# Modulation rows spread by TensorE, and two rows of expert 1's weights held in dead scratch

## What was changed

The spread of the modulation rows becomes products on TensorE: a column of the identity, repeated, picks one row of `mod`, and the result lies on 128 partitions in PSUM. VectorE reads the scale and shift rows there; ScalarE copies the gate rows to SBUF. The twelve transfers that repeated rows on partitions go. The first four w_gu rows of expert 0 are loaded one by one as each slot of the modulation's weights comes free, ahead of the store of the states; the others follow in two parts during the projection. Rows 2 and 3 of expert 1 are loaded into eight pieces of scratch that the trunk no longer needs (`spare`), so the first loads during the experts have an order of their own (`load_first`), and expert 1 takes its rows in the order 2, 3, 0, 1, 4 to 7. Expert 29 (E - 3) is loaded in four parts, as expert 30 was before. VectorE starts on the first half of an expert's product (`glu`) when that half is done, not when both are. Expert 1's rows, in `pe_pair`, and the waits on their semaphores follow; only the core of the diff is shown.

```diff
...
         gtb = view(r_hT, "p (n d) -> p n d", n=4)
-        at_a2 = top_ra + 1024
-        a2b = view(front[:, at_a2:at_a2 + 2048], "p (n d) -> p n d", n=4)
-        b2b = view(r_rk, "p (n d) -> p n d", n=4)
         mixn = view(r_a, "p (g d) -> p g d", g=G)
...
         wgu = view(ring[:, 0:16384], "p (k n) -> p k n", k=KC)
+        spare = (((r_mod[:, 0:512], r_mod[:, 512:1024]), (r_u[:, 0:512], r_u[:, 512:1024])),
+                 ((r_S, r_mid[:, 392:904]), (r_kk[:, 512:1024], r_S0)))
         at_L, at_ra = top_L + 2048, top_ra + 1024
...
                     .then_inc(in_ada[c % 4], 16)
+            sp.wait_ge(s["ex"], Q)
+            sp.dma_start(x1, x_in.rearrange("(g p) d -> p g d", p=P)).then_inc(s["in_x1"], 16)
+            sp.wait_ge(s["prep"], Q)
+            for k in range(4):
+                sp.wait_ge(s["ada_acc"], 13 + k)
+                load_gu_part(sp, 0, k, 0, 16, 1)
             sp.wait_ge(s["st_ev"], 2 * Q)
...
                 sp.dma_start(out.rearrange("(q h) i j -> (h i) q j", h=2), stS[:, d]).then_inc(s["stored"], 16)
-            sp.wait_ge(s["ex"], Q)
-            sp.dma_start(x1, x_in.rearrange("(g p) d -> p g d", p=P)).then_inc(s["in_x1"], 16)
-            sp.wait_ge(s["prep"], Q)
-            sp.wait_ge(s["ada_acc"], 16)
-            load_gu(sp, 0, 0)
             sp.wait_ge(s["st_mm"], Q)
-            sp.wait_ge(s["a2b"], 64)
             for hf in range(2):
                 load_dn(sp, 0, 0, hf)
+            def load_spare(k, r, hf):
+                sp.dma_start(spare[k - 2][r][hf], gu_src(1, k, k + 1)[:, 0, r * F + hf * 512:r * F + hf * 512 + 512])\
+                    .then_inc(in_gu[3 + k], 16)
             sp.wait_ge(s["gn_out"], Q)
             load_dn(sp, 1, 1, 0)
+            sp.wait_ge(s["stored"], 32)
+            load_spare(3, 0, 0)
+            load_spare(3, 0, 1)
+            sp.wait_ge(s["b2b"], 1)
+            load_gu_part(sp, 0, 4, 1, 32)
             sp.wait_ge(s["mix_mm"], 2 * G)
-            load_gu(sp, 0, 1)
+            load_gu_part(sp, 0, 6, 1, 32)
+            sp.wait_ge(s["mod_out"], 64)
+            sp.wait_ge(s["b2b"], 2)
+            for hf in range(2):
+                load_spare(2, 0, hf)
+            sp.wait_ge(s["x1_ss"], 4)
+            for hf in range(2):
+                load_spare(2, 1, hf)
             sp.wait_ge(s["logits"], 2 * G)
             load_dn(sp, 1, 1, 1)
+            load_spare(3, 1, 0)
+            sp.wait_ge(s["selm"], 2)
+            load_spare(3, 1, 1)
             def next_gu(before, e):
...
                     load_dn(sp, e, q, hf)
-            def load_pairs(base):
-                for k0, rows in ((0, 1), (1, 1), (2, 2), (4, 2), (6, 2)):
-                    sp.wait_ge(s["gu_used"], base * KC + (k0 + rows))
-                    load_gu_part(sp, 1, k0, k0 // 4, 16 * rows, rows)
-                with sp.Fori(0, AHEAD) as i:
+            def load_first():
+                for k0 in range(2):
+                    sp.wait_ge(s["gu_used"], k0 + 1)
+                    load_gu_part(sp, 1, k0, 0, 32, 1)
+                sp.wait_ge(s["gu_used"], 4)
+                load_gu_part(sp, 2, 2, 7, 64)
+                for k0 in (4, 6):
+                    sp.wait_ge(s["gu_used"], k0 + 2)
+                    load_gu_part(sp, 1, k0, 1, 32)
+                next_dn(0, 2, 0)
+                sp.wait_ge(s["gu_used"], KC + 4)
+                load_gu_part(sp, 2, 0, 0, 64)
+                sp.wait_ge(s["gu_used"], 2 * KC)
+                load_gu(sp, 2, 1)
+                next_dn(1, 3, 1)
+                next_gu(2, 3)
+            def load_pairs(base, first=False):
+                if first:
+                    load_first()
+                else:
+                    for k0, rows in ((0, 1), (1, 1), (2, 2), (4, 2), (6, 2)):
+                        sp.wait_ge(s["gu_used"], base * KC + (k0 + rows))
+                        load_gu_part(sp, 1, k0, k0 // 4, 16 * rows, rows)
+                with sp.Fori(int(first), AHEAD) as i:
                     next_dn(base + i * 2, i * 2 + 2, 0)
...
                 next_dn(base + AHEAD * 2 + 1, AHEAD * 2 + 3, 1)
-                with sp.Fori(AHEAD + 2, E // 2 - 1) as i:
+                with sp.Fori(AHEAD + 2, E // 2 - 2) as i:
                     next_gu(base + i * 2 - 1, i * 2)
...
                     next_dn(base + i * 2 - 1, i * 2 + 1, 1)
-                for e, parts in ((E - 2, ((0, 0, 2), (2, 2, 2), (1, 4, 2), (3, 6, 2))),
+                next_gu(base + E - 5, E - 4)
+                next_dn(base + E - 6, E - 4, 0)
+                for e, parts in ((E - 3, ((0, 0, 2), (2, 2, 2), (1, 4, 2), (3, 6, 2))),
+                                 (E - 2, ((0, 0, 2), (2, 2, 2), (1, 4, 2), (3, 6, 2))),
                                  (E - 1, ((0, 0, 2), (2, 2, 2), (1, 4, 2), (3, 6, 1), (4, 7, 1)))):
...
                         load_gu_part(sp, e, k0, at, 32 if at > 1 else 64, rows)
-                    if e == E - 2:
-                        next_dn(base + (E - 4), E - 2, 0)
-                next_dn(base + (E - 3), E - 1, 1)
-            load_pairs(0)
+                    next_dn(base + e - 2, e, e % 2)
+            load_pairs(0, first=True)
             sp.wait_ge(s["flag"], 1)
...
                     pe.wait_ge(s["xt_ready"], n * 2 + 2)
-                for k in range(KC):
+                for k in (2, 3, 0, 1, 4, 5, 6, 7) if first and q == 1 else range(KC):
+                    in_spare = first and q == 1 and k in (2, 3)
                     if k % 4 == 0:
                         pe.wait_ge(in_gu[k // 4], arrived)
-                    if last_pair and k in (2, 6):
-                        pe.wait_ge(in_gu[2 if k == 2 else 3], turn * 64 + (32 * q + 48))
+                    if in_spare:
+                        pe.wait_ge(in_gu[3 + k], 80)
+                    if first and q == 1 and k == 4:
+                        pe.wait_ge(in_gu[7], 80)
+                    if q in late and k in (2, 6):
+                        pe.wait_ge(in_gu[2 if k == 2 else 3], turn * 96 + (32 * (2 * last_pair + q) + 16))
                     if last_pair and k == 7 and q == 1:
...
                         for hf in range(2):
-                            last = pe.matmul(ps[r][64 * hf:64 * hf + 64, :], xT[:, k, S * q:S * q + S],
-                                             wgu[:, k, r * F + hf * 512:r * F + hf * 512 + 512],
+                            rows = spare[k - 2][r][hf] if in_spare else wgu[:, k, r * F + hf * 512:r * F + hf * 512 + 512]
+                            last = pe.matmul(ps[r][64 * hf:64 * hf + 64, :], xT[:, k, S * q:S * q + S], rows,
                                              start=False, stop=(k == KC - 1))
+                            if (k, r, hf) == (KC - 1, 0, 1):
+                                last.then_inc(s["glu_mm"], 1)
                     last.then_inc(s["gu_used"], 1)
...
                 last.then_inc(s["st_mm"], 1)
+            def spread(b, j0, banks, groups=range(G)):
+                for g in groups:
+                    for c in range(2):
+                        rows = slice(32 * (j0 + c), 32 * (j0 + c) + 32)
+                        row = 32 * (j0 + c) + g
+                        last = pe.matmul(ps[banks + 2 * g + c], ident[rows, row:row + 1].broadcast_to([32, P]), mod[rows, b, :],
+                                         start=True, stop=True)
+                return last
             norm_mean(Q - 1)
...
                     norm_var(Q - 1, ps[6])
+            pe.wait_ge(s["mod"], 2)
+            pe.wait_ge(s["vt"], Q)
+            pe.wait_ge(s["bo"], Q)
+            pe.wait_ge(s["gn_std"], Q)
+            spread(0, 0, 4).then_inc(s["gtb"], 1)
             pe.wait_ge(s["gn_out"], Q)
...
                 project(k, 0)
+            pe.wait_ge(s["gtb_ev"], 4)
+            spread(1, 0, 4).then_inc(s["a2b"], 1)
             for k in range(KC):
                 project(k, 1)
-            pe.wait_ge(s["mul1"], 2)
-            pe.wait_ge(s["vt"], Q)
-            pe.wait_ge(s["gn_cen"], Q)
+                if k == Q - 1:
+                    pe.wait_ge(s["mul1"], 2)
+                    spread(0, 2, 0, (0,)).then_inc(s["b2b"], 1)
             turn_h2(0)
-            keep_clock(2)
+            pe.wait_ge(s["mul1"], 4)
+            spread(0, 2, 0, (1,)).then_inc(s["b2b"], 1)
+            keep_clock(1)
             logits(0)
...
             pe.wait_ge(s["in_bdn"], 16)
-            with pe.Fori(0, E // 2 - 1) as i:
+            pe_pair(pe, 0, 0, first=True)
+            with pe.Fori(1, E // 2 - 2) as i:
                 pe_pair(pe, 0, i)
-            pe_pair(pe, 0, E // 2 - 1, last_pair=True)
+            pe_pair(pe, 0, E // 2 - 2, late=(1,))
+            pe_pair(pe, 0, E // 2 - 1, last_pair=True, late=(0, 1))
             pe.wait_ge(s["flag"], 1)
...
                     gather(pe, turn * (E // 2) + 1)
-                    with pe.Fori(0, E // 2 - 1) as i:
+                    with pe.Fori(0, E // 2 - 2) as i:
                         pe_pair(pe, turn * (E // 2), i)
```

(52 more changed lines are left out.)

## The computation

```python
def trunk_layer(x, mod, s0_f, s0_b, n_seg, p):
    sh1, sc1, gt1, sh2, sc2, gt2 = [mod[:, i][:, None, :] for i in range(N_MOD)]
    h = rms_norm(x, p['pre_mix_g']) * (1.0 + sc1) + sh1
    ...
    mix = jnp.concatenate([conv_out, rwkv_out], axis=-1) @ p['w_out']
    x = x + gt1 * rms_norm(mix, p['post_mix_g'])
    h2 = rms_norm(x, p['pre_ffn_g']) * (1.0 + sc2) + sh2
    x = x + gt2 * rms_norm(routed_ffn(h2, p), p['post_ffn_g'])
    return x, s_f, s_b

def expert_block(args):          # in routed_ffn, for each of the 32 experts
    idx, g, e = args
    xb = tok_pad[idx]
    gu = xb @ p['w_gu'][e] + p['b_gu'][e]
    x_glu, x_lin = gu[:, :D_FF], gu[:, D_FF:]
    x_glu = jnp.minimum(x_glu, SWIGLU_LIMIT)
    x_lin = jnp.clip(x_lin, -SWIGLU_LIMIT, SWIGLU_LIMIT)
    act = x_glu * jax.nn.sigmoid(SWIGLU_ALPHA * x_glu) * (x_lin + 1.0)
    out = act @ p['w_down'][e] + p['b_down'][e]
    return out.astype(jnp.float32) * g[:, None]
```

## The kernel as it stood

| | us |
|---|---|
| median of 3 runs (1242.78 to 1247.4) | 1245.08 |
| the profiled execution's own time | 1245.22 |
| its span in the profile | 1243.4 |
| TensorE busy (94%) | 1163.2 |
| VectorE busy (33%) | 410.4 |
| ScalarE busy (16%) | 202.5 |
| GpSimd busy (8%) | 97.8 |

### Profiler output for the unedited kernel

How to read it: one execution, slowest core, us unless ns; L and a number is a source line. 1 busy time by engine, 2 the same in 40 slices (tenths; PEclk the granted TensorE clock), 3 DMA queues, 4 the chain that set the end, 5 groups by cost and what they waited for, 6 DMA issues and landing times.

```text
span 1243.4 us, 15249 instructions
## 1 busy us (share of the span) xinstructions
PE 1163.2 (94%) x6030; PEld 553.0 (44%) x6030; DVE 410.4 (33%) x940; ACT 202.5 (16%) x447; POOL 97.8 (8%) x136
## 2 busy tenths in 40 slices
PE   5999999999999999999999898989999898989897
PEld 3886888874433333333343333333433333333332
DVE  0698778774412121212132121212122221212123
ACT  2312233333110101010111111110101111111102
POOL 1002664441000000000000000000000000000000
PEclk9999999999999999999999999999999999999999
DMA  9901453339999999999999999999999999999996
GB/s 372 386 15 49 178 219 136 136 102 378 427 433 429 429 428 431 430 431 434 432 433 427 433 427 435 428 425 429 425 435 430 431 430 430 432 430 433 423 425 245
DMA packets 36394, 456.37 MB, mean 367 GB/s; under 512 B 4832, under 2 KB 5360, under 8 KB 15368
## 3 DMA queue, kind: packets, MB, share of 16 engines
q1 hardware_dynamic: 34480, 451.82, 86.1%
q0 software_dynamic: 1568, 3.98, 1.0%
q10 hardware_dynamic: 312, 0.11, 0.0%
HBM read 454.56 MB, written 1.34 MB: 367 GB/s over the span
## 4 chain that ended last, share of the span: by engine, by line
PE 56%; DMA 40%; DVE 2%; issue 1%; ACT 1%; SPq 0%; ACTq 0%; DVEq 0%
DMA ring<-in_w_gu 39%; PE bank L541 25%; PE bank L578 5%; PE bank L660 4%; PE bank L772 2%; PE bank L762 2%; PE bank L869 2%; PE bank L503 1%; PE bank L771 1%; PE bank L493 1%; PE bank L670 1%; PE bank L655 1%; PE bank L711 1%; PE bank L601 1%; PE bank L528 1%
## 5 line engine op out<-in xcount | busy, mean ns | idle before, releaser
L541 PE MATMUL bank<-ring,front 128*64 128x512 f32 x2048 | 468.5, 613 | 39.6 <-DMA ring<-in_w_gu 39.6
L541 PEld LDWEIGHTS bank<-ring,front 128*64 128x64 f32 x2048 | 146.1, 140 | 359.8 <-issue 288.3
L1364 DVE TENSOR_SCALAR front<-bank 128x512 f32<-128x512 f32 x32 | 22.1, 692 | 516.6 <-PE bank L541 516.6
L578 PE MATMUL bank<-front 128*64 128x512 f32 x512 | 113.4, 595 | 8.1 <-ACT front L994 8.1
L578 PE MATMUL bank<-ring,front 128*64 128x512 f32 x512 | 113.4, 595 | 5.2 <-ACT front L994 5.2
L986 ACT ACTIVATE front<-front 128x512 f32<-128x512 f32 x32 | 20.2, 630 | 523.1 <-DVE front L1364 523.1
L1387 DVE COPY front<-bank 64x512 f32<-64x512 f32 x32 | 21.9, 683 | 165.3 <-PE bank L578 165.3
L578 PEld LDWEIGHTS bank<-front 128*64 128x64 f32 x512 | 35.3, 137 | 75.9 <-issue 64.0
L578 PEld LDWEIGHTS bank<-ring,front 128*64 128x64 f32 x512 | 36.5, 137 | 71.9 <-issue 71.4
L503 PE MATMUL bank<-front 128*128 128x512 f32 x136 | 62.9, 605 | 0.9 <-DVE front L1387 0.9
L1481 DVE SCALAR_TENSOR_TENSOR front<-front 128x286 f32<-128x286 f32 x120 | 58.8, 540 | 0.5
(11 more groups left out here) (259 smaller groups left out, 1011.9 us busy)
## 6 DMA issues: line engine op xcount, KB each, us to landing
ring<-in_w_gu SPq DMA_DIRECT2D x54, 4096.0 KB
ring<-in_w_down SPq DMA_DIRECT2D x32, 2048.0 KB, 19.2
front<-in_w_down SPq DMA_DIRECT2D x32, 2048.0 KB, 19.7
ring<-in_w_gu SPq DMA_DIRECT2D x18, 2048.0 KB
ring<-in_ada_w SPq DMA_DIRECT2D x24, 1024.0 KB, 11.1
ring<-in_w_in SPq DMA_DIRECT2D x5, 2048.0 KB, 19.8
ring<-in_w_out SPq DMA_DIRECT2D x1, 4096.0 KB, 13.5
ring<-in_w_gu SPq DMA_DIRECT2D x4, 1024.0 KB
```

What stands on the lines that cost most here:

```text
L541: last = pe.matmul(ps[r][64 * hf:64 * hf + 64, :], xT[:, k, S * q:S * q + S], wgu[:, k, r * F + hf * 512:r * F + hf * 512 + 512], start=Fa ...
L578: last = pe.matmul(ps[2][64 * c:64 * c + 64, :], actT[:, m, 64 * hf:64 * hf + 64], wdn[q][hf][:, m, c * 512:(c + 1) * 512], start=(k == 0) ...
```

## On the chip

New time over old: 0.9967, so close to no change.

The changed kernel takes 1240.69 us (median of 10 runs, 1239.73 to 1247.98) against 1245.38 us for ten runs of the kernel before: a ratio of 0.9967 with a 95% interval of 0.9955 to 0.9979, or 4.7 us less. The profiled execution took 1239.73 us, the fastest of the ten; its span is 1237.9 us. Ratios leave out slow runs; there was one in what follows, 1349.73 us at a granted clock of 0.85, in the kernel that loads the first four rows of expert 0 late.

A forecast was written before the change was run, and what follows sets the result against it. Expert-weight transfers at 430 GB/s were taken to set the end; 11 us of head start, less 3.5 us of later start, less 4 us of rests, gave 3.5 us faster: 1241.5 us, range 1233 to 1249.

The forecast's parts named there:

- head start: At the first expert's start: 4.9 MB more weights landed than before, worth 11 us if the start did not move.
- Transfers set the end: In the experts: from the third on, weights at 430 GB/s take 29.3 us an expert, against 26.4 us of TensorE work.
- What has landed at the start counts: At the first expert's start: 14 MB of weights landed before, transfers never resting; after, all 18.9 MB that fit can land.
- transfers of other things: Ahead of the experts, before the change: 4.6 MB moved is no weights, including 2.6 MB spread modulation rows and 1 MB x.
- The two products of a pair overlap: In the spread on TensorE: a pair uses different row groups, so ten products ahead of the projection's end cost about 4.4 us.
- way to the slow side: In the spread: without row-group overlap ten matmuls cost 8.7 us, transfers rest longer, end at 1249 us, 4 us slower.
- The start 3.5 us later: At the first expert's start: ten spread products cost about 4.4 us, less 0.8 us of idle time.
- The rests behind the start: With buffers full, transfers rest 1.7 us and some latency until first rows are released, then 3 us in the second expert.

## Afterwards

### Why the prediction held, and where its terms were off

The forecast was 1241.5 us, 3.5 us faster; 1240.69 us was measured, 4.7 us faster. The forecast drew its head start, the weights that have landed when the first expert starts, from three sources: earlier loads, no more transfers of spread rows, and room for two more rows (2.1 MB) of the second expert. The main cause of the gain is the last one. With these two rows put back into the ordinary order, and all else of the change kept but the order of the first loads, the kernel took 1247.31 us, a ratio of 1.0020 to the kernel before (0.9999 to 1.0040): the whole gain was gone. The trace of that kernel shows why the rest of the change only breaks even. At its first expert's start 3.0 MB less than before were left to move, 7.0 us; but the start came 2.4 us later, and the 80 us behind it moved 2.0 MB less, 4.6 us.

- **Transfers set the end.** The forecast said that experts go at the pace of 430 GB/s, not of TensorE. The trace after has 430 GB/s from 400 to 600 us too. The Trainium skill, "DMA: Bandwidth & Descriptors", Specifications, puts a ceiling of 435 GB/s on the way into SBUF; the trace comes to 430 (single slices of 31 us on the profile's page read up to 438).
- **What has landed at the start counts, and then the start itself.** With six extra products ahead of the projection's end the first expert of the changed kernel started 5.2 us later, nothing more had landed (386.94 MB left, for 386.93), and the time rose by 6 to 7 us. The same products in the kernel before moved the start by 3.2 us, of which 2.8 us were filled (390.34 MB left, for 391.55), and the time rose by 1.6 us, which is within its noise. Loading the first four rows of expert 0 some 5 to 8 us later changed nothing (1240.99 us), as the transfers rest anyway between 293 and 299 us and again near 305. So early loads and removed bytes have no price of their own once the buffers are full.
- **The head start of 11 us: about right.** The trace has 391.55 MB left at the first expert's start before and 386.93 after, 4.6 MB or 10.7 us, where the forecast had 4.9 MB. Its working was rougher than this: the transfers of other things, put at 4.6 MB, are named with 2.6 and 1 MB only, and the reads fell by 3.15 MB (454.56 to 451.41) with the spread rows. Nor had all that fits landed at the start: the last load of w_down was issued at 314.7 us and landed at 323.8, behind the start at 320.57.
- **The two products of a pair overlap.** The forecast took half the projection's pace, 4.4 us for ten products ahead of the projection's end. They took 1.92 + 1.92 + 1.06 = 4.9 us. Its way to the slow side, no overlap and 8.7 us, did not come (by the forecast's own terms that makes 0.9 us slower; the other 3 us of its 4 were longer rests, without a working). The Trainium skill, "TensorEngine Tiling (Array Packing)", Key Properties, says that different tiles can execute in parallel; the trace agrees, with four products of 32 rows and 512 columns in 1.92 us where four of the projection take 3.5 us.
- **The start 3.5 us later: mis-sized.** It came 2.4 us later. The projection's end moved by 4.4 us (253.3 to 257.7 us, counted from the same stage of the trunk). But from there to the first expert it took 15.3 us instead of 17.3, because TensorE's granted clock stayed at 1.00 from 310 to 320 us, where it had been 0.74. Nothing in the forecast spoke of the clock.
- **The rests behind the start: mis-sized the other way.** The forecast had 4 us. In the 80 us from the first expert's start the transfers moved 31.79 MB, before 34.27 MB; that is 5.8 us at 430 GB/s.
- **The sum.** A head start of 10.7 us less 2.4 less 5.8 is 2.5 us, and 4.7 us was measured. The other 2.2 us are not settled; they lie further behind, where 1 GB/s more over 800 us makes 1.9 us. Loading expert 29 in finer parts adds 0.9 us by the medians and perhaps nothing (1241.60 us without it). So it is in part luck that the forecast came so near: its errors in size nearly cancel.

Some of the gain goes with the clock, which the forecast left out. This is an estimate: of fifty executions of the kernel before, the ten with a mean granted clock of 0.985 or more have a median of 1243.2 us, the others 1245.8. Of the changed kernel nine of ten are at 0.985 or more, with a median of 1240.3. At a like clock 2.9 of the 4.7 us are left. In which stretch each of these executions lost its clock is not known.

The spread on TensorE helps by a way that the forecast did not name. It had counted the 2.6 MB of spread rows as transfer time saved. With the spread on transfers again and the room for the two rows kept, the kernel took 1243.07 us, 2.4 us more, and the trace shows that the bytes were not the reason: what was left at the first expert's start was the same 386.93 MB. Among the loads of weights the spread rows arrived up to 302.1 us, TensorE waited 5.49 us for VectorE, and the first expert started 2.1 us later. So beside a stream of weights the products bought an earlier start, though they cost 4.9 us of TensorE themselves. In the kernel before, which held loads of weights back until the scale rows had landed, there was no such wait of TensorE; a spread by transfers with that hold and with the room for the two rows was not tried.

### What to carry to other kernels

In a kernel that streams weights through a fixed set of buffers, ask what has landed at the moment when the first buffer is handed back, and whether the transfers rest there. If they rest, only more room or an earlier start is worth anything; loads issued earlier merely rest earlier. If they do not rest, a later start is mostly filled with transfers (2.8 of 3.2 us in the kernel before); that bytes removed there would count was not tried. Which of the two it is shows in the bytes left to move when the consumer starts, with and without a delay ahead of it.

### What the runs showed of the hardware

The granted clock fell in one kernel and not in another behind the same pause of TensorE. The first fence is the kernel before, the second the kernel before with six extra products; both are lines of the timeline, with the idle time ahead in brackets:

```profile
307.92 1.59 PE L882 MATMUL bank<-front 128*128 128x128 f32 x8 [1.67 <-DVE front L1695]
```

```profile
313.28 1.09 PE L882 MATMUL bank<-front 128*128 128x128 f32 x8 [1.66 <-DVE front L1697]
```

The same eight transposes took 1.59 us behind 1.67 us of idle time and 1.09 us behind 1.66 us. In the first kernel the granted clock stood at 0.50 from 310 to 314 us (1.2 GHz), in the second at 1.00 (2.4 GHz) from 300 to 322 us. These are one execution of each kernel. The pause alone does not decide it; what does was not tried. It is worth 2 us between the projection's end and the first expert (17.3 against 15.3 us), so a change that only moves instructions in time can win or lose that much.
